# Triangular solve of a chunked RWKV-7 layer: compact 64-column moving operands instead of block-diagonal 128x128 ones

**Profile.** The page is one execution under the profiler, slowest core; times in us unless marked ns, Lnnn a source line. Parts: engine busy times, 40 slices in busy tenths (PEclk is TensorE's granted clock), DMA queues, the critical chain, the costliest instruction groups (busy, mean ns, idle before and its releaser), DMA issues.

```text
span 3525.5 us, 42319 instructions
## 1 busy us (share of the span) xinstructions
PE 3269.2 (93%) x15738; PEld 2684.7 (76%) x15738; DVE 2341.8 (66%) x2331; ACT 1573.3 (45%) x1573; POOL 187.5 (5%) x212
## 2 busy tenths in 40 slices
PE   7978988999999979999999987679999999999996
PEld 6768977878788758778787865668888888888884
DVE  4644336467754556467755437559999999999995
ACT  2321214332223434332223225247777777777772
POOL 0000000000000000000000000001110111111110
PEclk9967969999999979999999997779999999999997
DMA  5200003324433203334433210259999999999993
GB/s 178 84 6 1 1 13 102 102 96 154 145 115 108 85 12 109 95 113 144 144 101 126 90 42 19 115 232 369 385 384 381 387 378 387 380 386 378 388 378 131
DMA packets 118820, 638.42 MB, mean 181 GB/s; under 512 B 13416, under 2 KB 13416, under 8 KB 68784
## 3 DMA queue, kind: packets, MB, share of 16 engines
q1 hardware_dynamic: 98592, 560.52, 42.5%
q0 software_dynamic: 20112, 76.24, 7.2%
HBM read 612.07 MB, written 24.64 MB: 181 GB/s over the span
## 4 chain that ended last, share of the span: by engine, by line
PE 75%; DVE 9%; ACT 1%; issue 1%; DMA 1%; DVEq 0%; SPq 0%; ACTq 0%; POOLq 0%
PE banks L328 25%; PE banks L2754 20%; PE banks L2771 10%; PE banks L1242 7%; PE banks L341 3%; DVE chunk_split L301 1%; PE banks L2748 1%; PE banks L2739 1%; PE banks L2760 1%; PE banks L760 1%; PE banks L783 1%; PE banks L2080 1%; DVE scratch L1340 0%; DVE scratch L389 0%; DVE scratch L1336 0%
## 5 line engine op out<-in xcount | busy, mean ns | idle before, releaser
L328 PE MATMUL banks<-x_scratch,chunk_split 128*128 128x512 f32 x3648 | 852.3, 394 | 36.4 <-DVE x_scratch L315 22.7
L328 PEld LDWEIGHTS banks<-x_scratch,chunk_split 128*128 128x128 f32 x3648 | 689.2, 190 | 192.0 <-issue 48.7
L295 ACT CAST chunk_split<-weight_ring 128x1024 fp32r<-128x1024 f32 x292 | 306.2, 1049 | 949.2 <-PE banks L328 710.1
L2754 PE MATMUL banks<-pair_split,rows 128*128 128x512 f32 x3072 | 710.1, 392 | 0.0
L2754 PEld LDWEIGHTS banks<-pair_split,rows 128*128 128x128 f32 x3072 | 578.9, 188 | 126.3
L301 DVE TENSOR_TENSOR chunk_split<-weight_ring,chunk_split 128x1024 fp32r<-128x1024 f32 x292 | 357.1, 1223 | 210.8 <-ACT chunk_split L295 202.2
L2771 PE MATMUL banks<-pair_split,hidden_t 128*128 128x512 f32 x1536 | 361.5, 395 | 6.1 <-DVE hidden_t L2866 6.1
L2771 PEld LDWEIGHTS banks<-pair_split,hidden_t 128*128 128x128 f32 x1536 | 285.7, 189 | 68.9 <-issue 6.3
L2533 DVE TENSOR_TENSOR pair_split<-mixed,pair_split 128x2048 fp32r<-128x2048 f32 x128 | 293.1, 2290 | 34.5 <-ACT pair_split L2528 34.5
L2533 DVE TENSOR_TENSOR pair_split<-scratch,pair_split 128x2048 fp32r<-128x2048 f32 x128 | 290.4, 2289 | 36.9 <-ACT pair_split L2528 36.8
L2533 DVE TENSOR_TENSOR pair_split<-weight_ring,pair_split 128x2048 fp32r<-128x2048 f32 x128 | 290.3, 2289 | 36.1 <-ACT pair_split L2528 36.1
(11 more groups left out here) (611 smaller groups left out, 3916.4 us busy)
## 6 DMA issues: line engine op xcount, KB each, us to landing
weight_ring<-in_weights SPq DMA_DIRECT2D x292, 512.0 KB, 3.6
mixed<-in_w SPq DMA_DIRECT2D x128, 1024.0 KB, 8.9
weight_ring<-in_w SPq DMA_DIRECT2D x128, 1024.0 KB, 7.6
scratch<-in_w SPq DMA_DIRECT2D x128, 1024.0 KB, 8.6
mixed<-in_w_ada POOLq DMA_DIRECT2D x48, 512.0 KB, 3.8
token_sums<-tables POOLq DMA_DIRECT2D x1, 2560.0 KB, 20.5
residual<-in_x POOLq DMA_DIRECT2D x4, 512.0 KB, 10.4
projected<-in_mem POOLq DMA_DIRECT2D x2, 1024.0 KB, 5.3
```

The costliest lines, as they stand in the source:

```text
L295: act.copy(chunk_split[:, 0, at:at + KB * P], flat(ring[:, n % RING])).then_inc(chunk_hi.sem, 1)
L328: mm = pe.matmul(lin.bank(j), chunk_split[:, a, at + k * P:at + (k + 1) * P], lin.split[b][k][:, 0:lin.tokens], start=(k, a, b) == (0, 0, ...
L2754: mm = pe.matmul(banks[:, n, :], rows[:, a, k, :], pair_split[k % SLOTS][:, b, n * T:(n + 1) * T], start=False, stop=(k, a) == (KB - 1, 1))
```

**Old kernel.**

| What | Value |
|---|---|
| Time, median of 3 runs | 3520.69 us (3519.0 to 3522.75) |
| Profiled execution: its own time | 3527.29 us |
| Profiled execution: span of the trace | 3525.5 us |
| Busy share of the span: PE, DVE, ACT | 93%, 66%, 45% |
| Mean granted TensorE clock, as a share of 2.4 GHz | 0.938 |
| First and last matmul start on the line of `mm` in `rwkv_solve` | 280.3 us, 461.1 us |

**Computes.**

```python
    A_ab = pair(a_dec, b_inv, strict)
    A_ak = pair(a_dec, k_inv, strict)
    A_rb = pair(r_dec, b_inv, incl)
    A_rk = pair(r_dec, k_inv, incl)
    N = r.shape[-1]
    rhs = jnp.concatenate([a_dec, jnp.einsum('bhnls,bhnsv->bhnlv', A_ak, v)], axis=-1)
    sol = lax.linalg.triangular_solve(jnp.eye(L, dtype=F32) - A_ab, rhs,
                                      left_side=True, lower=True, unit_diagonal=True)
    z_state, z_local = sol[..., :N], sol[..., N:]
    y_local = jnp.einsum('bhnls,bhnsv->bhnlv', A_rk, v)
```

**Patch.** Each moving operand of groups 2 to 10 becomes compact: of a tile's two diagonal blocks, the upper one stays in rows 0 to 63 and the lower one in rows 64 to 127, but both lie in the same 64 columns, so that a matmul moves 64 columns where it moved 128. Stationary operands stay block diagonal. New buffers `C1` and `C2` hold compact copies, `X` becomes compact, and `spread` writes a compact result into the diagonal blocks of a zeroed tile as two copies of 64 rows by 256 elements. The transpose of group 6 becomes a matmul of the spread `X` with two stacked 64x64 identities, ahead of which ACT spreads `X` (a new group 5 of its list). ACT also makes the first compact copies (a new group 1), and DVE's group 1 is split into two steps. Evictions into compact buffers are 256 elements wide where they were 512.

```diff
--- before.py
+++ after.py
...
-            ON_DVE, ON_ACT = (1, 2, 3, 4, 5, 8, 9, 10), (2, 3, 4, 6, 7, 11)
+            ON_DVE = [(1, 0), (1.5, 0), (1, 1), (1.5, 1)] + [(g, q) for g in (2, 3, 4, 5, 8, 9, 10) for q in range(2)]
+            ON_ACT = [(g, q) for g in (1, 2, 3, 4, 5, 6, 7, 11) for q in range(2)]
             p0 = pe_step.plan(4 * 22)
-            v0, a0 = dve_step.plan(4 * 2 * len(ON_DVE)), act_step.plan(4 * 2 * len(ON_ACT))
+            v0, a0 = dve_step.plan(1 + 4 * len(ON_DVE)) + 1, act_step.plan(4 * len(ON_ACT))
             a_dec, b_inv, k_inv, r_dec = RW["a_dec"], RW["b_inv"], RW["k_inv"], PROJ[:, 13:17, :]
             a_tok, v_tok = RW["a_tok"], RW["v_tok"]
-            names = ("M", "D", "ET", "AK", "X", "M2", "D2")
+            names = ("M", "D", "ET", "AK", "M2", "D2")
             buf = [{n: spare[7 * q + i] for i, n in enumerate(names)} for q in range(2)]
+            def compact(ap):
+                return ap.rearrange("p (a l) -> p a l", a=TT)
+            for q in range(2):
+                pair = spare[7 * q + 6]
+                buf[q].update(X=pair[:, 0:256], C1=pair[:, 256:512], C2=small[:, 256 * q:256 * q + 256])
+            eye = small[:, 512:576]
+            halves = ((slice(0, 64), slice(0, 64)), (slice(64, P), slice(64, P)))
...
-            def done(groups, base, g, a, q):
-                before = [n for n in groups if n < g]
-                pair, last = (a, before[-1]) if before else (a - 1, groups[-1])
-                return 0 if pair < 0 else base + 2 * len(groups) * pair + 2 * groups.index(last) + q + 1
+            def done(order, base, g, a, q):
+                before = [n for n, other in order if other == q and n < g]
+                pair, last = (a, before[-1]) if before else (a - 1, [n for n, other in order if other == q][-1])
+                return 0 if pair < 0 else base + len(order) * pair + order.index((last, q)) + 1
...
                             bank = [tiles(banks[:, 4 * q + n, :]) for n in range(4)]
-                            half = [banks[:, 4 * q + n, 0:256].rearrange("p (a v) -> p a v", a=TT) for n in range(4)]
+                            half = [compact(banks[:, 4 * q + n, 0:256]) for n in range(4)]
                             hc = slice((2 * a + q) * 64, (2 * a + q) * 64 + 64)
...
+                            def col(x):
+                                return lambda tt: compact(x)[:, tt, :]
...
+                            def to_half(n):
+                                return lambda tt: half[n][:, tt, :]
...
                                 mm(to_bank(0), chan(k_inv), chan(r_dec))
-                                mm(lambda tt: half[1][:, tt, :], blk(B["AK"]), lambda tt: v_tok[:, tt, hc])
-                                mm(to_bank(2), blk(B["M"]), blk(B["D"]))
-                                ins = mm(to_bank(3), blk(B["D"]), blk(B["M"]))
+                                mm(to_half(1), blk(B["AK"]), lambda tt: v_tok[:, tt, hc])
+                                mm(to_half(2), blk(B["M"]), col(B["C2"]))
+                                ins = mm(to_half(3), blk(B["D"]), col(B["C1"]))
                             elif g == 3:
                                 mm(lambda tt: bank[0][r, tt, :], lambda tt: v_tok[:, tt, hc], blk(B["D"]))
-                                mm(to_bank(1), blk(B["D2"]), blk(B["X"]))
-                                mm(to_bank(2), blk(B["M2"]), blk(B["D2"]))
-                                ins = mm(to_bank(3), blk(B["D2"]), blk(B["M2"]))
+                                mm(to_half(1), blk(B["D2"]), col(B["X"]))
+                                mm(to_half(2), blk(B["M2"]), col(B["C1"]))
+                                ins = mm(to_half(3), blk(B["D2"]), col(B["C2"]))
                             elif g == 4:
-                                mm(to_bank(1), blk(B["D"]), blk(B["X"]))
-                                ins = mm(to_bank(2), blk(B["M"]), blk(B["D"]))
+                                mm(to_half(1), blk(B["D"]), col(B["X"]))
+                                ins = mm(to_half(2), blk(B["M"]), col(B["C1"]))
                             elif g == 5:
-                                ins = mm(to_bank(1), blk(B["M2"]), blk(B["X"]))
+                                ins = mm(to_half(1), blk(B["M2"]), col(B["X"]))
                             elif g == 6:
-                                for tt in range(TT):
-                                    ins = pe.transpose(bank[2][:, tt, :], tiles(B["X"])[:, tt, :], mat["ident"])
+                                ins = mm(to_half(2), blk(B["D2"]), lambda tt: eye)
                             elif g == 7:
-                                ins = mm(to_bank(3), blk(B["ET"]), blk(B["D2"]))
+                                ins = mm(to_half(3), blk(B["ET"]), col(B["C1"]))
                             elif g in (8, 9, 10):
-                                ins = mm(to_bank(1), blk(B["D"]), blk(B[{8: "X", 9: "M", 10: "D2"}[g]]))
+                                ins = mm(to_half(1), blk(B["D"]), col(B[{8: "X", 9: "C2", 10: "C1"}[g]]))
                             else:
                                 mm(lambda tt: bank[2][r, tt, :], lambda tt: a_tok[:, tt, hc], blk(B["M"]))
-                                ins = mm(lambda tt: half[3][:, tt, :], blk(B["M"]),
-                                         lambda tt: B["AK"][:, tt * 64:(tt + 1) * 64])
+                                ins = mm(to_half(3), blk(B["M"]), lambda tt: compact(B["AK"][:, 0:256])[:, tt, :])
                             ins.then_inc(pe_step.sem, 1)
...
             def act(act):
+                def spread(wide, src):
+                    for rows, cols in halves:
+                        ins = act.copy(tiles(wide)[rows, :, cols], compact(src)[rows])
+                    return ins
                 for a in range(4):
-                    for g in ON_ACT:
-                        for q in range(2):
-                            B, r, h = buf[q], slice(64 * q, 64 * q + 64), 2 * a + q
-                            bk = [banks[:, 4 * q + n, :] for n in range(4)]
+                    for g, q in ON_ACT:
+                        B, r, h = buf[q], slice(64 * q, 64 * q + 64), 2 * a + q
+                        bk = [banks[:, 4 * q + n, :] for n in range(4)]
+                        half = [x[:, 0:256] for x in bk]
+                        if g in (1, 5):
+                            act.wait_ge(dve_step.sem, done(ON_DVE, v0, g + 0.1, a, q))
+                        else:
                             act.wait_ge(pe_step.sem, multiplied(g, a, q))
-                            if g == 2:
-                                act.copy(B["AK"][:, 0:256], bk[1][:, 0:256])
-                                act.copy(B["D2"], bk[2])
-                                ins = act.copy(B["M2"], bk[3])
-                            elif g == 3:
-                                act.copy(RW["y_local"][r, a, :], bk[0][r, :])
-                                act.copy(B["D"], bk[2])
-                                ins = act.copy(B["M"], bk[3])
-                            elif g == 4:
-                                ins = act.copy(B["M2"], bk[2])
-                            elif g == 6:
-                                ins = act.copy(B["D2"], bk[2])
-                            elif g == 7:
-                                ins = act.copy(B["D"], bk[3])
-                            else:
-                                act.copy(RW["zs"][r, a, :], bk[2][r, :])
-                                ins = act.copy(RW["z_local"][:, :, q * 256 + a * 64:q * 256 + a * 64 + 64],
-                                               bk[3][:, 0:256].rearrange("p (a v) -> p a v", a=TT))
-                            ins.then_inc(act_step.sem, 1)
+                        if g == 1:
+                            for c, wide in (("C1", "M"), ("C2", "D")):
+                                for rows, cols in halves:
+                                    ins = act.copy(compact(B[c])[rows], tiles(B[wide])[rows, :, cols])
+                        elif g == 2:
+                            act.copy(B["C1"], half[2])
+                            act.copy(B["C2"], half[3])
+                            spread(B["D2"], half[2])
+                            spread(B["M2"], half[3])
+                            ins = act.copy(B["AK"][:, 0:256], half[1])
+                        elif g == 3:
+                            act.copy(RW["y_local"][r, a, :], bk[0][r, :])
+                            spread(B["D"], half[2])
+                            act.copy(B["C1"], half[2])
+                            ins = spread(B["M"], half[3])
+                        elif g == 4:
+                            ins = spread(B["M2"], half[2])
+                        elif g == 5:
+                            ins = spread(B["D2"], B["X"])
+                        elif g == 6:
+                            ins = act.copy(B["C1"], half[2])
+                        elif g == 7:
+                            ins = spread(B["D"], half[3])
```

(54 more changed lines are left out.)

**After the run.** New time over old: 1.0347, so slower.

The change made the kernel slower: 3643.09 us (median of 4 runs, 3638.49 to 3654.56) against 3521.72 us for the kernel before on the same chip, a ratio of 1.0347 with a 95% interval of 1.0324 to 1.037. That is 121.4 us more.

What follows compares the result with a forecast made beforehand. TensorE was taken to bound the solve stage: about +3 us with the clock unchanged (3524 us), but +80 to +90 us if all of it ran at 1.2 GHz, somewhat less if the clock returned; forecast 3597 us, range 3518 to 3622 us.

Steps and rivals of the forecast that it cites:

- Halving the columns buys almost nothing: Some 770 converted solve-stage instructions: 64 moving columns cost nearly what 128 do, so the gain is 2 to 4 us.
- The clock decides, and is at the low level: Solve stage: half-width products keep most of it at 1.2 GHz, +80 to +90 us if nothing is warm.
- the price of an instruction at the low clock: Solve stage: about 0.192 to 0.229 us each; about 1,400 at 0.192 us are 270 us where it took 181.
- a clock that returns at times: Solve stage: the clock rises again at times, making the loss somewhat less than +80 to +90 us.
- The other terms, +3 us with the clock unchanged: Solve stage: 32 more products (about 4 us), 0.5 us stall per head pair, later group 1, less narrowing's gain: 3524 us.
- The way to the other side: Solve stage: clock stays at 1.00, narrower evictions close short waits, 3516 us; chance of faster by over 0.2%: 0.07.

**Why the prediction was right in its direction and short in its size.**

**The main cause.** The change moves 64 columns instead of 128 in about 770 of the solve's 1,408 matmul instructions (and in the 64 that replace its transposes), and with that TensorE's clock stays at 1.2 GHz (0.50) for the whole stage, although the engine is busy for over 99% of it. The stage took 306.2 us instead of 182.3. With the same operands moved twice, so that 128 columns went through again and all else stayed, the clock was 1.00 for most of the stage and the kernel took 3544.8 us instead of 3643.1. With the products of the kernel before narrowed alone (the second block of each tile is then left out), it took 3647.0 us against 3520.9. The stage starts at 0.50 in every kernel here, also before the change, where the full-width products raise it after about 20 us. What is shown is that the narrow products don't raise it. Whether a long stretch of them would lose a clock that is high already is open, and so is whether it goes by the columns moved or by those written, which change together in every run.

**Halving the columns buys almost nothing: right.** The prediction put the gain at 2 to 4 us, as narrow and wide products took nearly the same time in the trace before. At the full clock eight instructions took 0.90 us with 64 columns and 0.89 to 0.90 with 128, so it is nearer to nothing. That the weight load of 128 stationary columns keeps the pace is likely but not isolated: no product of the stage has both operands narrow, and those with 64 stationary and 128 moving columns were no faster (1.01 us for eight, at 303.95 us of the kernel before). The Trainium skill, page "TensorE: Matmul & The Clock Gate", section "LDWEIGHTS (loading the stationary operand)", says that a load's time goes with its columns and not with the contraction depth. The trace agrees on what a load's time goes with, though not in proportion: in the kernel before, the loads of 64 rows by 128 columns lasted 188 ns and those of 128 rows by 128 columns 192 ns as medians, and loads of 128 rows by 64 columns 136 ns.

**The clock decides, and is at the low level: right.** The prediction took it from group 1 of the kernel before, in which half of the rows move: from 290 to 295 us PE was busy for all of 5.00 us, and the clock was 0.50. Halving the columns proved to have the same effect. The same page of the Trainium skill, in its table of the two states (Part 1), gives 2.4 GHz to a busy engine and 1.2 GHz to an idle one. By busy time the trace does not agree: in the second of the four head pairs PE was busy for 76.24 of 76.24 us, at 0.50. The measurement decides; being issued to without a gap is not enough.

**The failed step: the price of an instruction at the low clock, and so the range.** The prediction said "about 1,400 instructions at 0.192 us are 270 us" and "+80 to +90 us". The 0.192 us came from products of 64 rows. The narrowed products have 128 rows and took 0.213 us each; with all others, the mean over the 1,408 instructions was 0.217 us (76.24 us for the 352 of a head pair), and 0.217 x 1,408 is 306 us. The trace before had a nearer row, 0.229 us for 128 by 128 at the low clock; the prediction named it and then summed with the other. By it the sum would have been about 320 us and the kernel about 3660 us, above the prediction's own upper end of 3622 us. The price is 36 of the 46 us by which the forecast of 3597 us was short. The rest is that the forecast lay some 10 us under its own sum, for a clock that returns at times, and it never did.

**The other terms, +3 us with the clock unchanged: too small, and hidden.** The prediction counted 32 more product instructions (4 us), a stall of 0.5 us for each head pair where ScalarE copies (spreads) `X` into the diagonal blocks, and a slightly later group 1. With the low clock none of the stalls shows, as PE never waits. With the columns repeated they do: the stage was 14.4 us longer than before. Its second head pair took 5.3 us more than the third of the kernel before, which ran wholly at 1.00. Of this the instructions were 0.9 us, as estimated (1 us a pair), and the waits 1.1 us, twice the estimate: the one for `X` was 0.29 us, and the prediction had missed a larger one of 0.76 us, for the spreading ahead of group 4. The largest part, 3.3 us, was the clock again, which falls around group 2 of each of the last three pairs where before the change it fell in two of them. That the longer wait there (0.93 us for 0.67) makes it fall more often is a guess that was not tested.

**The way to the other side** was a clock that stays at 1.00 with the narrower evictions closing the short waits, at 3516 us. Neither part happened: even with the clock mostly restored, by moving every column twice, the kernel took 3544.8 us, with more waiting and not less.

**What to carry to other kernels.**

Before making a moving operand narrower, compare what eight instructions take with the narrow and the wide form next to each other in the trace: here they took the same, and the columns saved bought no time. Then look at the granted clock and at which products raise it. In a stage that starts at the low clock, narrowing most of the products kept it there: a head pair took 76.2 us where 42.5 us is its time at the full clock. The same products in stretches of about 7 us between full ones cost nothing. And when a stage is priced at the low clock, take the row of the same shape, not of a similar one at hand.

**What the runs showed of the hardware that was not expected.**

Moving every column a second time for nothing made the kernel 98 us faster than the narrow one (3643.1 to 3544.8 us). PE over 99% busy for 306 us without one rise of the clock shows that a busy share of 9 in the page of the profile need not go with a high clock; the row of the clock has to be read beside it. What came before matters as well. With the columns repeated in the first head pair alone, the clock was 1.00 at the start of the second, fell to 0.50 ahead of its first half-width product, and stayed there to the end of the stage; in the kernel with all columns repeated the full-width products had it back after 7 us. And about 7 us of half-width products that met 1.00, in groups 7 to 10 of another kernel, left it at 1.00.
